# Where the turns of u stand in the merge stage of a two-block transformer kernel

### What does this kernel compute?

```python
ga = sigmoid(h @ w_gate_attn)                # gate of the attention branch
gh = sigmoid(h @ w_gate_hgrn)                # gate of the recurrent branch
m  = ga * (attn @ w_attn_proj) + gh * (hgrn @ w_hgrn_proj)
x  = x + m @ w_out
h2 = rms_norm(x, norm_ffn_g)                 # followed by the query of the experts
...
dots = einsum(h2, u[expert])                 # needs rows of u: [16384, 1024]
```

### What does the change do?

The list `places` says behind which entry of the stage a turn is put; an entry that stands there more than once takes more turns. The 46 turns are shared evenly over the places, of which there were 30 and are now 45. Before, the eight groups held 4, 5, 4, 5, 5, 4, 5 and 4 turns, and the first six output panels 2, 1, 2, 1, 2 and 2. After, each of the first six groups holds four, the last two none, the first six output panels three each, the seventh four and the last none. Nothing else differs.

```diff
--- before.py
+++ after.py
@@ -1028,7 +1028,7 @@
             specs.append(dict(kind="T", src=(m_hi, m_lo, ALLK), on="dve", after=[31],
                               evac=lambda bank, chain, m=m: nc.vector.tensor_tensor(xT[:, m], bank, xT[:, m], ALU.add)))
 
-        places = [4 * m for m in range(KD) for x in range(3)] + [4 * KD + m for m in range(KD - 2)]
+        places = [4 * m for m in range(KD - 2) for x in range(4)] + [4 * KD + m for m in range(KD - 1) for x in range(3)]
         panel_stage("mg", PAN["merge"], with_side(specs, lambda u, s: sum(turns_after(x, range(len(places)), T_MG)
                                                                           for x, y in enumerate(places) if y == u)),
                     weights=mg_weights)
```

### What did one profiled run look like?

One profiled execution on the slowest core, in us unless ns is written; L12 is line 12 of the kernel. 1 busy time (PEld: TensorE's weight loads), 2 busy tenths in 40 slices (PEclk: granted clock), 3 DMA queues, 4 the chain that ended last, 5 costly groups with the idle time before them and its releaser, 6 DMA issues. The chain is left out here.

```text
span 2447.3 us, 24440 instructions
## 1 busy us (share of the span) xinstructions
PE 2081.8 (85%) x8036; PEld 1398.3 (57%) x8036; DVE 1566.5 (64%) x3423; ACT 482.7 (20%) x1053; POOL 835.0 (34%) x637
## 2 busy tenths in 40 slices
PE   5998759876979998999998988888866659989977
PEld 4775748754835895565555555555522347734445
DVE  4567554445999985666666666666777776436752
ACT  3344022212211330000000000000000122335541
POOL 3420014423301005666555454544566233310002
PEclk8988569988989998999999999999988879999999
DMA  6988869994856459999999999999999522200001
GB/s 223 340 262 214 225 214 306 338 282 169 277 179 245 164 196 385 403 403 403 403 402 402 402 402 402 402 404 404 402 401 400 209 74 69 61 22 1 1 35 69
DMA packets 254077, 648.10 MB, mean 265 GB/s; under 512 B 20864, under 2 KB 119296, under 8 KB 252672
## 3 DMA queue, kind: packets, MB, share of 16 engines
q1 hardware_dynamic: 168560, 335.60, 39.8%
q0 software_dynamic: 73728, 268.47, 27.9%
q10 hardware_dynamic: 11664, 42.47, 5.2%
HBM read 560.48 MB, written 85.98 MB: 264 GB/s over the span
## 5 line engine op out<-in xcount | busy, mean ns | idle before, releaser
L1534 PE MATMUL ps<-arena 128*128 128x512 f32 x1024 | 519.4, 655 | 142.8 <-DVE arena L1391 101.8
L1402 DVE CUSTOM_DVE_ANT_0 arena<-arena 128x1024 bf16<-128x1024 f32 x256 | 313.1, 1224 | 250.9 <-DMA arena<-u_rows,expert 139.2
L1523 PE MATMUL ps<-rows_n,arena 128*128 128x256 f32 x2048 | 465.4, 380 | 0.0
L1523 PEld LDWEIGHTS ps<-rows_n,arena 128*128 128x128 f32 x2048 | 387.5, 191 | 96.4 <-issue 50.0
L1534 PEld LDWEIGHTS ps<-arena 128*128 128x128 f32 x1024 | 207.6, 209 | 398.9 <-issue 262.5
L1273 POOL DMA_INDIRECT arena<-u_rows,expert x256 | 289.3, 1130 | 312.1 <-DMA gates<-arena 169.2
L1273 POOL DMA_INDIRECT arena<-in_v,expert x192 | 207.8, 1082 | 323.1 <-DVE arena L1423 296.0
L199 DVE STREAM_TRANSPOSE tdst<-tsrc 128x1024 f32<-128x1024 f32 x128 | 153.8, 1226 | 159.3 <-DMA tsrc<-in_u 158.8
L1423 DVE SCALAR_TENSOR_TENSOR arena<-arena,wt 128x1024 f32<-128x1024 f32 x192 | 246.0, 1281 | 0.5
L1500 ACT ACTIVATE ge<-dots 128x2 f32<-128x2 f32 x128 | 26.0, 203 | 908.5 <-DVE dots L1402 908.5
L244 POOL TENSOR_TENSOR in_wlo<-in_raw,in_whi 128x1024 fp32r<-128x1024 f32 x45 | 115.4, 2567 | 231.7 <-ACT in_whi L240 231.7
(11 more groups left out here) (383 smaller groups left out, 3005.3 us busy)
## 6 DMA issues: line engine op xcount, KB each, us to landing
tsrc<-in_u SPq DMA_DIRECT2D x64, 1024.0 KB, 9.0
u_rows<-tdst SPq DMA_DIRECT2D x256, 256.0 KB, 5.4
arena<-in_u SPq DMA_DIRECT2D x128, 512.0 KB, 10.4
arena<-in_v SPq DMA_DIRECT2D x128, 512.0 KB, 11.5
in_raw<-in_panels ACTq DMA_DIRECT2D x37, 512.0 KB, 4.1
gates<-arena SPq DMA_DIRECT2D x8, 2048.0 KB, 8.7
arena<-gates SPq DMA_DIRECT2D x32, 512.0 KB, 18.7
mg_raw<-in_panels ACTq DMA_DIRECT2D x28, 512.0 KB, 6.1
```

Source lines behind the costliest of these rows:

```text
L1402: nc.vector.tensor_tensor_reduce(out=junk[:, n % 2], in0=u_slot[n % NU], in1=hrows[:, n // NPICK], scale=1.0, scalar=0.0, op0=ALU.mult, op ...
L1523: mm = nc.tensor.matmul(ps[:, j % 2, 0:TD], ud[:, j % RJ, k], rows_n2[:, 0, k], start=k == 0, stop=k == KD - 1)
L1534: mm = nc.tensor.matmul(ps[:, 4 + 2 * t + c], park[:, j % NPK, t * P:(t + 1) * P], vd[:, j % RJ, c * T:(c + 1) * T], start=j == 0, stop=j ...
```

### What were the times without the change?

| | |
|---|---|
| median of 3 runs | 2460.21 us (2450.05 to 2463.08) |
| profiled execution, its own time | 2449.04 us |
| its span | 2447.3 us |
| mean granted TensorE clock | 0.913 of full speed |
| PE / PE weight load busy | 2081.8 us (85%) / 1398.3 us (57%) |
| DVE (VectorE) busy | 1566.5 us (64%) |
| ACT (ScalarE) / POOL (GpSimd) busy | 482.7 us (20%) / 835.0 us (34%) |
| the 128 transposes of the turns | 153.8 us busy, 1226 ns each, 159.3 us idle ahead of them, 158.8 of it for their loads |
| merge stage in the span | 350 to 554 us |

### What was predicted before the run?

The prediction took the load-paced pairs of turns before the last `xT` to bound the stage's end: 7 to 8 us later despite 20 us less wait, plus 3 us in the norm, about 10 us slower: 2470 us, between 2456 and 2484 us.

### What happened to the run time?

Slower: a run takes 0.83% more time than it did.

| | before | after |
|---|---|---|
| median of 8 runs each | 2452.45 us (2441.07 to 2463.08) | 2472.03 us (2465.52 to 2482.71) |
| ratio after / before | | 1.0083, 95% interval 1.0059 to 1.0107 |
| profiled execution, its own time | 2449.04 us | 2465.52 us |
| its span | 2447.3 us | 2463.7 us |
| mean granted TensorE clock | 0.913 | 0.908 |

The change made the kernel 19.6 us slower (2472.03 - 2452.45). The median of before had been 2460.21 us over three runs and is 2452.45 us over eight; all eight count here.

The account below looks back on a forecast made before the run.

Parts of the forecast that it names:

- TensorE stands 23.81 us for the last `m_lo` because VectorE takes turns only as fast as the loads arrive: Before the first output panel: 36 turns of `u` stand ahead of the last `m_lo` evacuation, paced by loads; 23.81 us wait.
- The change frees about 20 us of that wait: Before the output panels: only 24 turns ahead, so panels run from 486.5 instead of 506.6 us, 20 us less wait.
- the slow clock: First output panel matmuls after the wait: about 1.5 us less slow clock (eight matmuls took 3.78 us, later 2.03 us).
- 22 turns stand before the last `xT`, which moves out by 7 to 8 us: End of the merge stage: eleven pairs precede the last panel's evacuation, moving the last `xT` from 553.6 to about 561.5 us.
- the third pair: Behind the output panels: two pairs are ready at 492 us; the third, loaded after the first, comes near 503 us.
- the pace: Late pairs behind the output panels: eight periods of about 7.0 us, between 6.3 us and 7.3 us.
- The sums of the norm start at the low clock, 3 us more: Norm after the merge stage: TensorE idles some 29 us, so its 7.13 us of sums take 3 us more.
- Later stages hold: Stages behind the merge stage and norm: unchanged, as the total number of turns is unchanged.
- The strongest way to the other side, pairs every 5.5 us once the weights are out of the way: Late pairs: every 5.5 us, last turn done by 549 us, stage ends 5 us earlier, 2455 us; faster by over 0.5%: 0.12.
- The total: Whole kernel: about 10 us slower, 2470 us; within 0.5%: 0.48, slower by over 0.5%: 0.40.

### Why was the prediction right in direction and half the size?

Main cause of the measured outcome: the turns of `u` (blocks of 128 x 1024 that VectorE transposes between a load and four stores, beside the matmuls) come in pairs whose pace the transfers and their issue set (7.5 us a pair, DMA engines 97% busy at 303 GB/s), and the change let the transfers rest. With no turn in the last two groups the DMA engines were 39% busy for 47 us instead of working on. Eleven pairs were then left for the output panels, whose matmuls last 46 us, and the last evacuation of the stage stood behind all of them. The new order saved 18.4 us up to the first evacuation of an output panel and lost 38.0 us from there to the last one. The number that shows it: with two pairs put back into that rest the stage took 206.7 us instead of 223.5 us and the kernel 2460.07 us instead of 2472.03 us, while TensorE's wait ahead of the output panels stayed at 4.95 us. The stage lengths are of one trace each; they scatter by some 3 us (223.5 and 220.6 us in two kernels with the same order of turns).

- "TensorE stands 23.81 us for the last `m_lo` because VectorE takes turns only as fast as the loads arrive": right. With the load bytes cut to an eighth (the rest of the buffers left stale), the order of before waited 4.95 us and the kernel took 2430.51 us.
- "The change frees about 20 us of that wait": nearly. The wait fell to 4.96 us. But I had also let the slow clock go, 1.5 us, and it stayed. The last merge matmul ends at about 475.7 us; after 4.96 us without work the next eight matmuls took 3.78 us and the eight after them 3.00 us, against 2.03 us later, and the granted clock from 480 to 489 us was 0.64. The granted clock stood at half of full speed, that is 1.2 of 2.4 GHz, over the whole of 555 to 565 us, where TensorE did nothing. The Trainium skill, TensorE: Matmul & The Clock Gate, section What's actually happening, states that "the default state is throttled, and activity releases the throttle"; the rows agree. The first output panel took 8.5 us, not the 5.6 us that I summed.
- "22 turns stand before the last `xT`, which moves out by 7 to 8 us": right in mechanism, and the failed term in size. From the start of the stage the last `xT` came 19.6 us later (223.5 against 203.9 us). Four parts of the sum were short, by 11.8 us together, against the forecast of 211.1 us to the start of that evacuation (561.5 - 350.4; measured 222.8): the start of the output panels by 1.0 us, the first panel by 2.9 us, the third pair, which came 14.8 us after the first `xT` evacuation and not 11, by 3.8 us (its load was issued at 495.27 us, behind the four stores of the first pair, and the turns of that pair began 8.7 us after that), and the pace, 7.52 us where I took 7.0, by 4.1 us over eight periods. Taking a pace below the measured 7.3 us because the weights would be gone was the error: 2.1 MB at 337 GB/s are 6.2 us (not the 6.3 that I wrote), but the engines moved 303 GB/s, and the load of the next pair is issued behind four stores. With the load issued first the pairs came every 6.87 us, at 325 GB/s and 100% busy, and the kernel took 2465.64 us. How much of that is the order of issue is known only as 0.3 to 0.65 us a pair, as the kernel with nothing but its last issues moved had pairs every 7.20 us.
- Missed, a term put at nothing: the barrier between the stage and the norm. The last pair is now the last thing in the stage, and SyncE needs 3.75 us for its four stores and 1.32 us for a load before it reaches the barrier. That added 4.7 us. With these issues moved behind the barrier the gap was 0.99 us and the kernel took 2468.72 us, which by the time alone is not clear of the changed kernel's 2472.03 us.
- "The sums of the norm start at the low clock, 3 us more": they did take 9.70 instead of 7.13 us, after 45.04 us of idle time and not 29, but the total shows none of it. The 0.54 that I gave as the clock after the wait is the mean over 485 to 507 us, nearly all of it inside the wait. From the first square of the norm to the first ranking of the query stage it was 40.4 us before and 40.5 us after; TensorE's idle time ahead of the query panels fell from 18.11 to 16.46 us.
- "Later stages hold": yes, the rankings took 100.8 us before and 100.5 us after.
- "The strongest way to the other side, pairs every 5.5 us once the weights are out of the way": no. Pairs came that fast only with an eighth of the load bytes (5.25 us).
- The total: I added 10 us to a median of 2460.21 us and said 2470 us. The measured 2472.03 us lies close to it only because the median of before, over eight runs, is 7.8 us lower; the difference itself was 19.6 us, twice what I forecast, and beyond the 0.5% to which I had given the most weight.

What stays open: in the new order with small loads the pace of 5.25 us may be SyncE's, which was issuing for 90% of the time, or that of the DMA engines, 94% busy, or that of the loop of turn, issue and landing; no run separates them. And in the traces the stages add up to 23.2 us from the merge stage on, in the medians to 19.6 us; parts of a few microseconds are not told from the scatter by the times.

### What carries over to other kernels?

Side work that is bound by its transfers has a clock of its own: a stretch without it is not a saving but a debt, paid where the units missed come due. Here the wait of TensorE ahead of the output panels was visible and the transfers' rest wasn't, as it stands in no wait of the critical engine; look at the DMA share of every stretch before moving such work. Moving twelve turns two stages on made the stage 38.8 us shorter and the kernel, by the medians, only about 7 us faster than the changed one (2465.11 against 2472.03 us), since the debt came due there: price a moved unit by the pace of its supply, not by the engine's time for it. And let no DMA issue stand as the last work ahead of a barrier.

### What did the runs show of the hardware?

- Issues add up in one queue. Four stores of 256 KB and one load of 1 MB took SyncE 3.75 + 1.32 us at the end of the stage, two thirds of the pace of 7.52 us a pair. The Trainium skill, DMA: Bandwidth & Descriptors, section Issuing engines are not separate DMA queues, calls the time on the sequencer to initiate a DMA "usually small relative to the DMA itself". Taken one by one the trace agrees: 0.94 us a store against 5.0 us to its landing, and 1.32 us a load against 9.0 us (medians of the late pairs).
- The same load took 0.39 us to issue each time it went ahead of the stores, and 0.47 to 1.39 us behind them in the changed kernel's late pairs. Its rows in SyncE's queue, in the run with the load first:

```profile
560.10 0.39 SPq L165 DMA_DIRECT2D tsrc<-in_u  x1
560.53 3.26 SPq L181 DMA_DIRECT2D u_rows<-tdst  x4
```

- DMA engines that were 94, 97 and 100% busy moved 244 GB/s with small loads, 303 in the changed kernel and 325 with the load first: "busy" has no fixed rate, and a pace is better taken from rows of the same mix.
- The time at which the merge stage begins wanders from 343.6 to 353.9 us between kernels whose code ahead of it is the same, as much as half of the effect under study.
